# Adaptive layer norm of a streaming-encoder block: second half of the modulation summed on VectorE, high parts and normalisation dealt out anew

**Trace summary.** How to read it: one execution, slowest core, us unless ns; L and a number is a source line. 1 busy time by engine, 2 the same in 40 slices (tenths; PEclk the granted TensorE clock), 3 DMA queues, 4 the chain that set the end, 5 groups by cost and what they waited for, 6 DMA issues and landing times.

```text
span 723.3 us, 10009 instructions; the slowest of 8 cores (717.0 to 723.3 us)
## 1 busy us (share of the span) xinstructions
PE 671.5 (93%) x3592; PEld 562.3 (78%) x3592; DVE 427.6 (59%) x936; ACT 251.7 (35%) x551; POOL 219.5 (30%) x303
## 2 busy tenths in 40 slices
PE   1696998999999999999999999999999999999793
PEld 0144676888988898889888988898889888988672
DVE  4468944556355635563657375836383638389977
ACT  1215773232324232423242334333333333347401
POOL 0004673041413131313131313231323132314842
PEclk9987998999999999999999999999999999999997
DMA  7995001000000000000000000000000000037131
GB/s 242 333 319 169 1 1 58 30 30 30 31 29 30 30 30 30 29 31 30 30 30 29 30 30 30 30 29 30 30 30 30 30 30 30 30 113 266 60 146 58
DMA packets 19778, 47.12 MB, mean 65 GB/s; under 512 B 1808, under 2 KB 6160, under 8 KB 19728
## 3 DMA queue, kind: packets, MB, share of 16 engines
q1 hardware_dynamic: 19728, 46.47, 19.4%
HBM read 45.42 MB, written 1.05 MB: 64 GB/s over the span
## 4 chain that ended last, share of the span: by engine, by line
PE 83%; DVE 6%; issue 4%; DMA 3%; ACT 2%; SPq 2%; POOL 1%; DVEq 0%; POOLq 0%; ACTq 0%
PE proj L1377 17%; PE proj L1379 17%; PE proj L1378 17%; PE st L1452 10%; PE po L1490 9%; DMA w_ada_sb<-in_w_ada 3%; PE misc L1475 2%; PE misc L1317 1%; PE st L1307 1%; POOL h_lo L567 1%; PE misc L1460 1%; PE po L1495 1%; SPq L486 1%; PE proj L1413 1%; ACT h_hi L658 1%
## 5 line engine op out<-in xcount | busy, mean ns | idle before, releaser
L1377 PE MATMUL proj<-h_hi,w_hi 128*128 128x512 f32 (+1 forms) x608 | 252.5, 415 | 0.0
L1379 PE MATMUL proj<-h_hi,w_lo 128*128 128x512 f32 (+1 forms) x608 | 225.4, 371 | 0.0
L1378 PE MATMUL proj<-h_lo,w_hi 128*128 128x512 f32 (+1 forms) x608 | 224.8, 370 | 0.0
L1379 PEld LDWEIGHTS proj<-h_hi,w_lo 128*128 128x128 f32 x608 | 115.0, 189 | 19.7
L1378 PEld LDWEIGHTS proj<-h_lo,w_hi 128*128 128x128 f32 x608 | 115.9, 191 | 13.4
L1377 PEld LDWEIGHTS proj<-h_hi,w_hi 128*128 128x128 f32 x608 | 115.7, 190 | 13.7 <-issue 0.2
L592 POOL TENSOR_TENSOR sums<-scores 128x256 f32<-128x256 f32 x15 | 11.1, 737 | 368.6 <-ACT scores L718 368.6
L599 POOL TENSOR_TENSOR sums<-scores,sums 128x224 f32<-128x224 f32 (+6 forms) x210 | 105.4, 502 | 23.6 <-POOL sums L599 0.4
L1452 PE MATMUL st<-q_pad,k_t 128*128 128x64 f32 (+7 forms) x512 | 93.0, 304 | 0.8 <-ACT q_pad L679 0.6
L1452 PEld LDWEIGHTS st<-q_pad,k_t 128*128 128x128 f32 x512 | 82.8, 190 | 12.0 <-ACT q_pad L679 0.7
L1120 DVE TENSOR_TENSOR scores<-scores,misc 128x512 f32<-128x512 f32 (+3 forms) x120 | 45.7, 449 | 62.5 <-PE misc L1469 62.5
(11 more groups left out here) (216 smaller groups left out, 838.9 us busy)
## 6 DMA issues: line engine op xcount, KB each, us to landing
w_raw<-in_w_blocks SPq DMA_DIRECT2D x32, 512.0 KB, 3.3
w_ada_sb<-in_w_ada SPq DMA_DIRECT2D x16, 512.0 KB, 17.0
early_hi<-in_x SPq DMA_DIRECT2D x8, 512.0 KB, 14.1
w_raw<-in_w_gate SPq DMA_DIRECT2D x8, 512.0 KB, 4.1
late_lo<-in_x SPq DMA_DIRECT2D x4, 512.0 KB, 9.2
late_lo<-in_w_out SPq DMA_DIRECT2D x4, 512.0 KB, 5.7
late_hi<-in_w_out SPq DMA_DIRECT2D x4, 512.0 KB, 7.0
y_t<-in_x SPq DMA_DIRECT2D x2, 512.0 KB, 19.7
```

The lines of the kernel that those rows point to most:

```text
L1377: pe.matmul(out_ap, w_hi[:, b % 2, k, :], hi, start=(k == 0), stop=False)
L1378: pe.matmul(out_ap, w_hi[:, b % 2, k, :], lo, start=False, stop=False)
L1379: ins = pe.matmul(out_ap, w_lo[:, b % 2, k, :], hi, start=False, stop=(k == KT - 1))
```

**Starting point.**

| what | value |
|---|---|
| median of 3 runs | 725.67 us (724.33 to 726.01) |
| the profiled execution, its own time | 725.08 us |
| span of its slowest core | 723.3 us (cores: 717.0 to 723.3) |
| TensorE busy | 671.5 us, 93% of the span |
| VectorE, ScalarE, GpSimd busy | 59%, 35%, 30% |
| granted TensorE clock 35 to 54 us, 54 to 64, 64 to 72 | 0.82, 0.75, 0.68 of full speed |
| granted clock 72 to 114 us, 114 to 124, 124 to the end | 0.99 to 1.00, 0.68, 0.99 |
| VectorE busy 35 to 54 us, 72 to 83, 83 to 98 | 13.37, 10.79, 13.35 us |
| DMA share 28 to 54 us, 54 to 64, 64 to 72 | 1.00, 0.89, 0.20 |
| TensorE's waits for GpSimd's `h_lo`, 28 to 125 us | 3.6 us |

**Task.**

```python
def reference(x, c, w_in, ...):
    ada = silu(c) @ w_ada + b_ada                       # c: (1, 1024), w_ada: (1024, 3072)
    shift, scale, gate = split(ada, 3)
    h = layernorm(x) * (1 + scale) + shift              # x: (2048, 1024)
    proj = h @ w_in                                     # w_in: (1024, 4104), f32
    aq, ak, av, ag, bq, bk, bv, bg, bf = split(proj)
    ya = diff_attention(aq, ak, av, rel_bias, lam, norm_g)
    log_f = log_sigmoid(bf + b_forget)
    yb = forgetting_attention(bq, bk, bv, log_f)
    y = concat(ya * silu(ag), yb * silu(bg)) @ w_out
    return layernorm_affine(alpha * x + gate * y, ln_g, ln_b)
```

**Patch.** The second half's shift row is no longer summed by TensorE. VectorE sums shift and scale of that half together, 1024 columns wide, and `modulation_columns` takes both from there. High parts: ScalarE makes all of chunk 0, VectorE all of chunks 1 to 3. Normalisation: VectorE has 2 of 4 tiles of chunks 0 and 1 and 1 of 4 of chunks 2 and 3, ScalarE the others, and VectorE's share stands one step sooner in its order. The low part of the first weight block goes to GpSimd. The high and low parts of weight block 1 (the queries) move ahead in the orders of ScalarE and VectorE.

```diff
--- before.py
+++ after.py
@@ -348,16 +348,12 @@
             return x_slot(ch, j)[:, k // 4, (k % 4) * P:(k % 4 + 1) * P]
 
         def norm_on_dve(ch, j):
-            return ch > 0 or j < TPC // 2
+            return j < (TPC // 2 if ch < 2 else 1)
 
         def normalized(ch, on_dve):
             return sum(norm_on_dve(u, j) == on_dve for u in range(ch + 1) for j in range(TPC))
 
-        def shift_row(half):
-            return k_t[0:1, half * CH:(half + 1) * CH]
-
-        def scale_sum(half):
-            return k_t[:, (2 + half) * CH:(3 + half) * CH]
+        shift_row, scale_sum, both_sum = k_t[0:1, 0:CH], k_t[:, CH:2 * CH], k_t[:, 2 * CH:4 * CH]
 
 
 
@@ -402,7 +398,7 @@
         def hi_on_dve(t):
 
             ch, k = divmod(t, KT)
-            return k < KT // 2 if ch == 0 else k in (0, 2, 6)
+            return ch > 0
 
         def h_top(t):
 
@@ -416,7 +412,7 @@
 
         def w_lo_on_dve(b):
 
-            return b % 2 == 0 or b == 1
+            return b > 0 and (b % 2 == 0 or b == 1)
 
         def w_split(b):
 
@@ -499,7 +495,7 @@
                 sp.dma_start(rel_diag[at, i * A_HEADS:(i + 1) * A_HEADS], rel_bias).then_inc(sel_in, 16)
             load_block(1)
 
-            sp.wait_ge(ada_rows, 2)
+            sp.wait_ge(ada_rows, 1)
             sp.wait_ge(ada_acc, 2 * KT)
             load_x(3)
             for b in range(2, 4 * GROUPS):
@@ -574,6 +570,7 @@
             pool.wait_ge(bf_step, 2)
             pool.tensor_tensor(bf_w[:, :, LO_AT:BF_COLS], bf_raw, bf_w[:, :, 0:B_HEADS].bitcast(F32), ALU.subtract).then_inc(bf_ready, 1)
 
+            split_lo(0)
             for t in range(NC * KT):
                 if not lo_on_dve(t):
                     split_h(t)
@@ -724,40 +721,41 @@
                 act.wait_ge(ln_done, g + 1)
                 act.activation(rms_inv, rms_inv, ACT.Exp, scale=-0.5).then_inc(rms_ready, 1)
 
-            def normalize(ch):
+            def normalize(ch, tiles):
 
                 act.wait_ge(norm_ready, ch + 1)
-                for j in range(TPC):
+                for j in tiles:
                     if norm_on_dve(ch, j):
                         continue
                     act.activation(x_slot(ch, j), x_slot(ch, j), ACT.Identity, scale=rstd[:, j:j + 1], bias=mean_rstd[:, j:j + 1]).then_inc(xn_ready_a, 1)
 
             inverse_deviation(0)
-            normalize(0)
-            for half in range(2):
-                act.wait_ge(ada_rows, half + 1)
-                act.activation(shift_row(half), misc[half][0:1, :], ACT.Copy).then_inc(ada_copied, 1)
-                if half == 0:
-                    split_hi(0)
-                act.wait_ge(mod_ready, 2 * (half + 1))
-                if half == 0:
-                    for k in range(KT // 2):
-                        modulate(k)
+            normalize(0, range(TPC))
+            act.wait_ge(ada_rows, 1)
+            act.activation(shift_row, misc[0][0:1, :], ACT.Copy).then_inc(ada_copied, 1)
+            split_hi(0)
+            act.wait_ge(mod_ready, 2)
+            for t in range(NC * KT):
+                ch, k = divmod(t, KT)
+                if t == KT // 2:
                     act.wait_ge(lam_ready, 2)
                     act.activation(lam_sum[:, :], lam_sum[:, :], ACT.Exp).then_inc(lam_ready, 1)
-            for t in range(KT // 2, NC * KT):
-                ch, k = divmod(t, KT)
+                    act.wait_ge(mod_ready, 4)
                 modulate(t)
                 if not hi_on_dve(t):
                     top(t)
                 if ch == 0 and k == KT - 2:
                     inverse_deviation(1)
+                if ch == 0 and k == KT - 1:
+                    normalize(1, range(TPC))
                 if ch and k == 2:
                     if ch + 1 < NC:
                         inverse_deviation(ch + 1)
                     take_k(0, ch - 1)
                     take_z(ch - 1)
-                if ch == NC - 1 and k == 4:
+                if ch and ch + 1 < NC and 3 <= k < 2 + TPC:
+                    normalize(ch + 1, range(k - 2, k - 1))
+                if ch == NC - 2 and k == KT - 1:
                     split_hi(1)
             take_k(0, NC - 1)
             take_z(NC - 1)
@@ -934,7 +932,8 @@
 
                 half, k = divmod(n, KT)
                 dve.wait_ge(ada_in[n], 16)
-                total, src = scale_sum(half), w_ada_sb[:, half, k, 1, :]
+                total = both_sum if half else scale_sum
+                src = w_ada_sb[:, 1, k].rearrange("p s n -> p (s n)") if half else w_ada_sb[:, 0, k, 1, :]
                 if k:
                     dve.wait_ge(ada_acc, n)
                     ins = dve.scalar_tensor_tensor(total, src, silu_c[:, k:k + 1], total, ALU.mult, ALU.add)
@@ -965,12 +964,12 @@
             for n in range(KT):
                 sum_scale(n)
             modulation(0)
-            split_w_lo(0)
-            lambda_products()
             for k in range(KT // 2):
-                split_h(k)
                 sum_scale(KT + 2 * k)
                 sum_scale(KT + 2 * k + 1)
+                split_h(k)
+                if k == 0:
+                    lambda_products()
             lambdas()
             half_stats(1, 0)
             half_stats(1, 1)
@@ -1016,15 +1015,15 @@
                             half_stats(ch + 1, TPC + 2 * k + 1)
                         if k == 1:
                             statistics(ch + 1)
-                        if k == 3:
+                        if k == 2:
                             deviation(ch + 1)
                             normalize(ch + 1)
                     if ch + 2 < NC and k >= 4:
                         half_stats(ch + 2, k - 4)
-                    if k == 5:
+                    if ch == NC - 1 and k == 3:
+                        split_w_lo(1)
+                    if k == KT - 1:
                         take_z(ch - 1)
-                    if ch == NC - 1 and k == 5:
-                        split_w_lo(1)
             bias_tables()
             split_w_lo(2)
             take_z(NC - 1)
@@ -1312,10 +1311,9 @@
 
             def shift_step(n):
 
-                half, k = divmod(n, KT)
                 pe.wait_ge(ada_in[n], 16)
-                ins = pe.matmul(misc[half][0:1, :], silu_c[:, k:k + 1], w_ada_sb[:, half, k, 0, :], start=(k == 0), stop=(k == KT - 1))
-                if k == KT - 1:
+                ins = pe.matmul(misc[0][0:1, :], silu_c[:, n:n + 1], w_ada_sb[:, 0, n, 0, :], start=(n == 0), stop=(n == KT - 1))
+                if n == KT - 1:
                     ins.then_inc(ada_rows, 1)
 
             def modulation_columns(half):
@@ -1323,20 +1321,21 @@
                 if half == 0:
                     pe.wait_ge(ones_ready, 2)
                 pe.wait_ge(ada_acc, KT * (half + 1))
-                for j in range(TPC):
-                    at = KT + half * TPC + j
-                    pe.matmul(po[:, at:at + 1], scale_sum(half)[:, j * P:(j + 1) * P], ones[:, 0:1], start=True, stop=True)
-                pe.wait_ge(ada_copied, half + 1)
-                for j in range(TPC):
-                    at = half * TPC + j
-                    ins = pe.transpose(po[:, at:at + 1], shift_row(half)[:, j * P:(j + 1) * P], ones[0:1, 0:1])
+                sums_of = [(KT, scale_sum)] if half == 0 else [(0, both_sum[:, 0:CH]), (KT, both_sum[:, CH:2 * CH])]
+                for base, total in sums_of:
+                    for j in range(TPC):
+                        at = base + half * TPC + j
+                        ins = pe.matmul(po[:, at:at + 1], total[:, j * P:(j + 1) * P], ones[:, 0:1], start=True, stop=True)
+                if half == 0:
+                    pe.wait_ge(ada_copied, 1)
+                    for j in range(TPC):
+                        ins = pe.transpose(po[:, j:j + 1], shift_row[:, j * P:(j + 1) * P], ones[0:1, 0:1])
                 ins.then_inc(ada_cols, 1)
 
             for n in range(KT):
                 shift_step(n)
             for t in range(3):
                 transpose_x(t)
-            shift_step(KT)
             modulation_columns(0)
             transpose_x(3)
 
@@ -1400,10 +1399,6 @@
                     pe.wait_ge(bf_ready, 1)
                 for k in range(KT):
                     t = ch * KT + k
-                    if ch == 0 and k < KT // 2:
-                        shift_step(KT + 1 + 2 * k)
-                        if k < KT // 2 - 1:
-                            shift_step(KT + 2 + 2 * k)
                     if t == KT // 2:
                         modulation_columns(1)
                     if t and t + AHEAD < NC * KT:
@@ -1419,7 +1414,7 @@
                     ins = pe.matmul(logits[0:BF_COLS, :], bf_w[:, k, :], lo, start=False, stop=(k == KT - 1))
                     if k == KT - 1:
                         ins.then_inc(z_done_p, 1)
-                    if ch and k == 4:
+                    if ch and k == 3:
                         turn_z(ch - 1)
                     if ch == 2 and k == 1:
                         near_bias()
```

**Predicted.** The prediction took TensorE to fill the long loop, so gains in the first 124 us come off the end: 725.7 - 5 (start) - 5.5 (chunks 1 to 3) = 715.2 us; predicted 715 us, range 709.5 to 720.5.

**Effect.** The kernel now needs 1.3% less time.

The changed kernel took 715.88 us (median of four; three of them 715.12 to 715.97), the kernel before 725.84 us beside it: a ratio of 0.9866, 95% interval 0.9844 to 0.9889, that is 9.7 us faster (8.1 to 11.3). The forecast was 715 us.

What follows compares the result with a forecast made beforehand.

Steps and rivals of the forecast that it cites:

- They can run about 2.5 us sooner: Start of the stage: without one product of the second half's weights ahead, the first modulation columns run about 2.5 us sooner.
- 1.35 us for one wide sum ... 3.4 us for each of four steps: Second half's sums on DVE: 1.35 us per 1024-column sum; with the low part, 3.4 us for each of four steps.
- ACT starts on the second half at about 49 us: Second half of the modulation: after last products, columns and modulation, ACT starts at about 49 us instead of 53.89.
- Transposes at about 59: Chunk 1, after statistics and normalisation: transposes at about 59 us instead of 64.09.
- its normalisation, shared with ACT, saves another half microsecond: Chunk 1: normalisation shared with ACT saves another half microsecond, less what ACT's added work takes.
- The whole term, 5 us: Term one, start of the stage up to chunk 1's transposes: 5 us saved.
- With all high parts on DVE, the weight split moved ahead and normalisation mostly on ACT ... the last stall should go: Chunks 1 to 3: last stall goes with its slow steps, 4 to 5 us; earlier ones in part, 1 us.
- Its term of 5.5 us: Term two, chunks 1 to 3: 5.5 us saved from stalls, after 0.5 given back.
- 0.5 back for new waits on DVE: Chunks 1 to 3: 0.5 us of the gain given back for new waits on DVE.
- A microsecond won before it should be a microsecond off the end: Long projection and attention loop, filled by TensorE (93% of the span): time won ahead of it comes fully off the end.

**Why the time was forecast well, and which step of the forecast missed.**

The kernel went from 725.84 to 715.88 us, ratio 0.9866 (0.9844 to 0.9889). Two things made it, and each was undone in a run of its own.

**The start, 4.5 us on the median core.** Step 5 begins when chunk 1 is normalised, which hangs on the second half of the modulation. Before, TensorE had the second half's shift row to sum: one product ahead of the first modulation columns, then two ahead of each of steps 0 to 2 and one ahead of step 3, 0.9 us each at full clock. Now VectorE sums shift and scale together, two wide sums of 1.3 us and a low part of 0.7 us in 3.2 us. The gain is there at step 0 already, whose first product starts 4.7 us sooner (33.8 instead of 38.5 us); from step 0 to step 5 the kernel before takes 23.9 us and the changed one 24.1. Two parts make the 4.7 us, on the median core. The first columns come 1.8 us sooner, as they no longer stand behind a product with the second half's first weight piece; over a microsecond of such a difference can be the landings' own, as the same order gave 31.1 us in the kernel before and 32.3 us with the old sums put back. And from the last of these columns to step 0 it takes 4.6 us instead of 7.4; with the old sums put back and all else as changed it takes 6.8. The kernel before, slowest core, shows the two products (four instructions, at a granted clock of 0.50) that stood there, and step 0 behind them:

```profile
37.17 3.57 PE L1317 MATMUL misc<-w_ada_sb,silu_c 128*1 128x512 f32 x4
...
40.68 0.80 PE L1413 MATMUL proj<-h_hi,w_hi 128*128 128x512 f32 x1
```

With the old sums back the kernel took 720.41 us and step 5 stood at 62.6 us, as before. With the new sums but the high parts of steps 0 to 3 on VectorE it took 719.43 us: step 0 started at 34.6 us, but VectorE then needed 4.0 us a step instead of 3.2, and step 5 stood at 62.0 us. So the gain is of the pair: VectorE takes over what held TensorE up, and ACT makes room on VectorE. One rival is open: no run moved only the one product ahead of the first columns, on TensorE as before, so how much of the 4.5 us that alone would have brought is not shown.

**Steps 5 to 31, 3.7 us.** The cause is the way back of the forget logits, which the forecast did not see. In each of chunks 1 to 3 TensorE turned the logits of the chunk before behind the products of the fifth step (k = 4), and VectorE took them behind its sixth step (k = 5), with the high part of the seventh (k = 6) behind that in its order. VectorE ran ahead and then stood still until TensorE came to the turn; the high part was ready to be made all the while. POOL's low part and TensorE's product followed late. In the kernel before, ahead of step 30, the timeline shows it (L1389 turns the logits, L1006 takes them, L901 is the high part):

```profile
110.36 0.43 PE L1389 MATMUL misc<-consts_sb,v_t 40*128 40x40 f32 x4
110.73 0.51 PE L1413 MATMUL proj<-h_hi,w_hi 128*128 128x512 f32 x1
110.84 0.19 DVE L1006 COPY log_f<-misc 128x32 f32<-128x32 f32 x1 [7.92 <-PE misc L1389]
...
111.17 1.22 DVE L912 TENSOR_TENSOR w_lo<-w_raw,w_hi 128x1024 fp32r<-128x1024 f32 x1
...
112.30 0.81 DVE L901 TENSOR_SCALAR h_hi<-st,scale,shift 128x512 fp32r<-128x512 f32 x1
...
113.19 2.49 POOL L567 TENSOR_TENSOR h_lo<-work,h_hi 128x512 fp32r<-128x512 f32 x2 [3.59 <-DVE h_hi L901]
...
114.50 0.80 PE L1413 MATMUL proj<-h_hi,w_hi 128*128 128x512 f32 x1 [2.35 <-POOL h_lo L567]
```

VectorE had been idle for 7.92 us. Four kernels give the sizes of steps 5 to 31: 50.6 us in the kernel before; 49.9 us with everything changed but the logits (718.14 us); 46.9 us with only the logits moved, the turn one step up and the take to the end of the chunk (721.40 us, 4.1 us faster than before); 46.9 us with both. So the new deal of high parts and normalisation and the earlier weight split, which the forecast took for the cause, are worth 0.7 us as long as VectorE waits for the logits, and nothing once it doesn't: with the logits moved and the old deal in chunks 1 to 3 these steps took 46.9 us too. In the rows above the weight split stands for 1.22 us between the wait and the high part, so it is probably what step 30 saved there; no run moved the split alone.

Point by point:

- *"They can run about 2.5 us sooner"*, the first modulation columns: on the slowest cores they had ended at 33.6 us and now end at 29.8, 3.8 us sooner, of which 0.9 us is that the first transposes started at 27.15 instead of 28.03 us. On the median core it was 1.8 us.
- *"1.35 us for one wide sum ... 3.4 us for each of four steps"*: 1.28 to 1.34 us and 3.2 us. Right; the first one, which only multiplies, took 1.77 us.
- *"ACT starts on the second half at about 49 us"*: at 47.60. *"Transposes at about 59"*: at 57.36. *"its normalisation, shared with ACT, saves another half microsecond"*: from step 4 to step 5 it took 7.65 us instead of 8.12. The whole term, 5 us, measured 4.5 us on the median core, 6.8 us between the two slowest ones (64.86 to 58.10 us for step 5).
- *"With all high parts on DVE, the weight split moved ahead and normalisation mostly on ACT ... the last stall should go"*: here the forecast missed. The stall went, but these three were not what made it go: without the logits' move, step 30 still came 2.64 us behind step 29 (3.78 before, 1.15 after). The row of step 30's first product, at 114.50 us, named POOL's low part, POOL's row named VectorE's high part, and there the reading stopped; the rows ahead of that high part (above) name TensorE. The diff had the lines that moved the logits, and neither the description of the change nor the forecast spoke of them. Its term of 5.5 us measured 3.7 us on the median core and 5.0 us between the slowest ones, where step 31 ran at half the clock besides. That slow step was counted as part of the stall, but only one of eight cores had it: start to start 2.30 us, on the others 1.26.
- *"0.5 back for new waits on DVE"*: the distances up to steps 11 and 19 grew by about 0.9 and 0.5 us, and the stall of 1.7 us ahead of step 14 went. The deal of high parts and normalisation decides which of the two a kernel has: with the old deal and all else as changed, the first two went and 2.97 us came back at step 14.
- *"A microsecond won before it should be a microsecond off the end"*: right, the loop took 599.6 to 603.0 us after and 599.7 to 602.3 before.

So the sum came out within 1 us. The first term was right in its mechanism and near in its size. The second, 5.5 us, was wrong in its mechanism: what it counted on brings 0.7 us, and the 3.7 us measured come from a move that it did not name. That the sum fits all the same is luck; without the logits' move the changed kernel took 718.14 us.

**What to carry to other kernels.**

When a wait row names an engine, follow that engine's own idle time back until it names something that is truly late; here it led from GpSimd to VectorE and back to TensorE itself, a circle made by nothing but the order of two small instructions. A short transfer of results between two engines that run at different leads belongs where the leading engine has nothing urgent behind it. And a task moved from a full engine to a half-full one pays only if that engine's order has room at that very stretch: try the move and the making of room together, as each alone can measure next to nothing: here 0.4 us at step 5 for the one and none for the other, and 4.5 us for both.

**What the runs showed of the hardware.**

- VectorE and GpSimd get in each other's way. In the kernel before, VectorE normalised two tiles of 128 x 1024 in 1.52 us (0.76 us each) at 61.07 us, when GpSimd had just gone idle, and four tiles in 5.99 us (1.50 us each) from 73.87 us on, when GpSimd was making low parts, which took 1.65 and 1.73 us there instead of 1.28. The Trainium skill, "SBUF — State Buffer", section "Who interferes with whom", says that a VectorE instruction of this kind can run in a mode that uses the port pair shared with GpSimd, and that then whoever issues first holds the pair for its whole instruction while the other is blocked; the doubled tile time agrees with it. In the changed kernel VectorE has one of these tiles in each of chunks 2 and 3; it did the first at 67.43 us, with GpSimd idle, in 0.81 us. ACT takes about 1.2 us for each of the others, and GpSimd's low parts beside them took their usual 1.28 us. Steps 5 to 31 took 46.9 us with either deal, so it brought nothing there.

```profile
73.87 5.99 DVE L895 TENSOR_SCALAR early_hi<-early_hi,mean_var,rstd 128x1024 f32<-128x1024 f32 x4
...
75.24 1.65 POOL L567 TENSOR_TENSOR h_lo<-acc_max,h_hi 128x512 fp32r<-128x512 f32 x1
```

- A TensorE that had waited ran the next small products at a lower clock, just when they were wanted. The 16 small products for the columns took 2.37 us in the changed kernel, where the granted clock was 0.79 over 44.0 to 47.5 us, and 3.41 us in the kernel with VectorE making the high parts of steps 0 to 3, at a clock of 0.50. Ahead of them TensorE had been busy for 4.24 of 6 us (38 to 44) in the first, for 3.43 of 7 us (40 to 47) in the second. That is 1.0 us more on the path. 0.50 and 1.00 are the two levels of 1.2 and 2.4 GHz; the Trainium skill, "TensorE: Matmul & The Clock Gate", section "What's actually happening", has the slow one as the default that activity lifts, and the two stretches agree with it: the one behind less work ran at the lower clock.
- The cores of the changed kernel enter the loop close together in the execution traced: 109.4 to 110.3 us, against 117.3 to 123.6 before. Before, step 0 was already spread over 38.0 to 41.4 us. On every core it came 7.2 to 7.5 us behind the last of the first columns, and the three latest cores had these behind a weight piece that reached TensorE only at 30.8 to 32.1 us. The slowest core sets the time, so some of the gain may lie in this. How large that part is stays open: with only the logits put back step 5 was spread over 57.0 to 62.6 us, and with the old deal of high parts over 57.7 to 60.8 us, with nothing changed ahead of it in either kernel.
